# Experts and finish of a hybrid decoder layer in one block, with overlaid buffers and the expert rows loaded by SyncE and ScalarE

## The chip, the cores and the metric

One core of one Trainium2 chip runs the whole kernel in one launch. The metric is the device time in microseconds (us). TensorE (PE) multiplies matrices and transposes, VectorE (DVE) and ScalarE (ACT) do the elementwise work, GpSimd (POOL) and SyncE (SP) mostly issue DMAs here; ScalarE can issue them too. Each engine takes its instructions in program order and waits on semaphores.

## The reference

One layer of a decoder for 1024 prompt tokens and 8 decode tokens, in float32. Attention and merge come first; they take more than half of the time and are not changed. What matters is the end of the layer:

```
def channel_and_ple(x, p, g_moe, w_rg, b_rg, w_re, b_re, w_up, w_gate, w_down, g_ple, w_pg, w_pp):
    x = x + hier_moe(rmsnorm(x, g_moe), w_rg, b_rg, w_re, b_re, w_up, w_gate, w_down)
    gate = jax.nn.sigmoid(rmsnorm(x, g_ple) @ w_pg)
    return x + gate * (p @ w_pp)
...
y_prompt = rmsnorm(xp, g_final)
y_sample = rmsnorm(xs, g_final)
```

`hier_moe` sends each token to two of 32 experts; an expert computes `(silu(x @ w_gate) * (x @ w_up)) @ w_down` and the two results are added with weights.

## The kernel before

**Experts** (`experts`, L2426). Tokens are sorted by expert into blocks of 128 rows. A loop over pairs of blocks gathers the rows, loads the expert's weights (wg, wu, wd), splits weights and rows into a high and a low part, and multiplies with three products each. ScalarE copies the result of a block into `y` (L2620), and POOL scatters it into the DRAM tensor `ys` (L2740), which holds two rows per token. The semaphores `x_y_out[0]` and `x_y_out[1]` count landed scatters. At its end (`end`, L2509) SP loads w_pg over wg and wu for the finish.

**Finish** (`finish`, L2757), a block of its own, so all engines meet at a barrier before it. It goes over nine token tiles, which `at(n)` orders: turn 0 is the tile of 8 decode rows, turns 1 to 8 are the prompt tiles of 128 rows. A turn has these steps:

- `mixed` (DVE, L2967): h + w0*y0 + w1*y1, two instructions, with h from `h_kept` and the two expert rows y from `ys` in the buffer `y2`, which has room for two turns. It waits for `hs_in[t]` and `y_in[t % 2]`.
- `square`, `norm_mean`, `norm_root`, `norm_inv` (ACT and DVE): the scale of the norm.
- `turn` (PE, L2845), `turned` (DVE, L2987), `high_parts` (ACT, L2900), `low_parts` (DVE, L2993): transpose, multiply by g_ple, split.
- `gated_half` (PE), two halves of 24 matmuls, and `gate_out` (ACT, L2908), the sigmoid.
- `gated` (DVE, L3004 and L3007): times `pps` (p @ w_pp, kept in `pp_kept`), added to h.
- `last_square`, `last_mean`, `last_root`, `last_norm` (the last on DVE, L3036): the final norm into `yo`, counted by `yo_full`.

The order of each engine is written out by hand, with the turns overlapped. On VectorE one pass of the loop reads:

```
for v in range(1, TT - 1):
    turned(v + 1)
    low_parts(v + 1)
    if v + 2 < TT:
        mixed(v + 2)
    gated(v - 1)
    ...
    last_norm(v - 1)
```

SP loads h_kept and pps and stores the outputs (L2816 to L2820): it waits for `yo_full` of turn v, stores the turn, then loads pps for turn v + 2. POOL loads the expert rows into `y2` (L2831 to L2835): it waits until turn t - 2 has been mixed, then issues the two loads of turn t. POOL has nothing else to do there.

Of the kernel before, what the change touches and what calls it, by code (L numbers as in the profile page):

```python
# [19 lines left out]
P = 128  # L20
D = 1024
# [2404 lines left out]
def experts(nc, g):  # L2426
# [6 lines left out]
    with ctx:  # L2433
# [7 lines left out]
        sg, gs, hm = (sb(n, [P, FE]) for n in ("sg", "gs", "hm"))  # L2441
# [4 lines left out]
        G, U_ = ps("G", [P, FE]), ps("U", [P, FE])  # L2446
# [15 lines left out]
        Wd = g["w_down"].rearrange("a e (p k) f -> (a e) p k f", p=P)  # L2462
        block = ctx.enter_context(nc.Block())
# [24 lines left out]
        def _(sp):  # L2488
# [19 lines left out]

            def end(np_):  # L2509
                load_down(np_ * 2 - 1, 1, np_ - 1)  # L2510
                wpg = g["w_pg"].rearrange("a (p k) n -> (a p) k n", p=P)
                for c, (dst, cut, done) in enumerate(((wg, gl_full, wg_in), (wu, ul_full, wu_in))):
                    for half in range(2):
                        sp.wait_ge(cut, np_ * 4 + (half - 1))
                        sp.dma_start(dst[:, HALVES[half], :], wpg[:, HALVES[half], c * FE:(c + 1) * FE])\
                            .then_inc(done[half], 16)

# [73 lines left out]

        @block.scalar
        def _(act):
# [48 lines left out]
            def end(np_):  # L2642
# [10 lines left out]
                output(last, 1, np_ - 1)  # L2653

            passes(act, step, end)

# [66 lines left out]
        @block.gpsimd  # L2723
        def _(pool):
            def gather(n, b, it):
                need(pool, tpx_full, it * 2 + (b - 1))
                pool.tensor_copy(idx[:, 0, b:b + 1], from_token[:, bass.ds(n, 1)]).then_inc(idx_full, 1)
                pool.wait_ge(idx_full, n + 1)
                pool.sem_inc(gather_due, 1)
                pool.indirect_dma_start(x[:, b, :], None, xs[0:NT, :],  # L2730
                                        bass.IndirectOffsetOnAxis(ap=idx[:, 0, b:b + 1], axis=0), bounds_check=NT - 1, oob_is_err=False)\
                    .then_inc(x_in[b], 16)

            def scatter(n, b, it):
                need(pool, y_out[b], it * 16)
                pool.tensor_copy(idx[:, 1, b:b + 1], to_row[:, bass.ds(n, 1)]).then_inc(row_full, 1)
                pool.wait_ge(row_full, n + 1)
                pool.wait_ge(y_read, n * 2 + 2)
                pool.sem_inc(scatter_due, 1)
                pool.indirect_dma_start(ys[0:ASG, :], bass.IndirectOffsetOnAxis(ap=idx[:, 1, b:b + 1], axis=0),  # L2740
                                        y[:, b, :], None, bounds_check=ASG - 1, oob_is_err=False).then_inc(y_out[b], 16)

            def step(it, j):
                if not (isinstance(it, int) and it == 0):
                    gather(it * 2 + j, j, it)
                four = lag(it, j, 4)
                if four:
                    scatter(*four)

            def end(np_):  # L2750
                for back in range(4):
                    scatter(np_ * 2 - 4 + back, back % 2, np_ - 2 + back // 2)

            passes(pool, step, end)


def finish(nc, g, y_of):  # L2757


    ctx = ExitStack()  # L2760
    with ctx:
        sb = lambda n, s, d=F32: ctx.enter_context(nc.sbuf_tensor("f_" + n, s, d))
        sem = lambda n: ctx.enter_context(nc.semaphore("f_" + n))
        ps = lambda n, s: ctx.enter_context(nc.psum_tensor("f_" + n, s, F32))
        C = D // 2
        rows_landed = sem("rows_landed")
        h = g["u2"]
        at = lambda n: TT - 1 if n == 0 else n - 1
        hs_in = [sem(f"h_in{t}") for t in range(TT)]
        wpgh, wpgl = (g["x_wgh"], g["x_wuh"]), (g["x_wgl"], g["x_wul"])  # L2770
        freed = [g[n][:, :, :].rearrange("p k n -> p (k n)").rearrange("p (b n) -> p b n", b=4) for n in ("x_wg", "x_wu")]
        gp = sb("gp", [P, KD])
        gf = sb("gf", [P, D])
        y2 = sb("y2", [P, 2, 2, D])
        sq = g["x_x"][:, 0, :]
        st = sb("st", [P, 7, TT])
        near8, sig, _, yo = (freed[j][:, 2 * i:2 * i + 2, :] for j in range(2) for i in range(2))
        near8 = near8[0:DEC, 0, :]
        pps = sb("pps", [P, 2, D])
        raw = (g["x_wg"], g["x_wu"])  # L2780
        uT8 = sb("uT8", [P, KD, DEC])
        uT = g["x_x"][:, 1, :].rearrange("p (k n) -> p k n", k=KD)
        uTh, uTl = (sb(n, [P, 2, KD, P], F32R) for n in ("uTh", "uTl"))
        tp = ps("tp", [P, KD, P])
        gate = ps("gate", [P, D])
        gate8 = ps("gate8", [P, D])
        quads = sem("quads")
        gp_in, gf_in, ssq, mean, root, inv, tp_full, uT_full, uTh_full, uTl_full, \
            gate_full, sig_full, mix, h_full, ssq2, mean2, \
            root2, inv2, yo_full = map(sem, (  # L2790
                "gp_in", "gf_in", "ssq", "mean", "root", "inv", "tp_full", "uT_full", "uTh_full",
                "uTl_full", "gate_full", "sig_full", "mix", "h_full", "ssq2", "mean2", "root2", "inv2", "yo_full"))
        pps_in, y_out = ([sem(f"{n}{b}") for b in range(2)] for n in ("pps_in", "y_out"))
        y_in = g["pool_dma"][5:7]
        halves = sem("halves")
        wt, ys, ident = (g[n] for n in ("wt", "ys", "ident"))
        block = ctx.enter_context(nc.Block())

        @block.sync
        def _(sp):  # L2800
            sp.dma_start(gp[:, :], g["g_ple"].rearrange("a (p k) -> (a p) k", p=P)).then_inc(gp_in, 16)
            def load_h(t):
                sp.dma_start(h[0:rows(at(t)), at(t), :], g["h_kept"][at(t) * P:at(t) * P + rows(at(t)), :]).then_inc(hs_in[t], 16)

            def load_pps(t):
                sp.dma_start(pps[0:rows(at(t)), t % 2, :], g["pp_kept"][at(t) * P:at(t) * P + rows(at(t)), :]).then_inc(pps_in[t % 2], 16)

            load_h(0)
            load_h(1)
            load_pps(0)  # L2810
            sp.wait_ge(y_in[1], 32)
            sp.dma_start(gf[:, :], g["g_final"].unsqueeze(0).broadcast_to([P, D])).then_inc(gf_in, 16)
            load_pps(1)
            for t in range(2, TT):
                load_h(t)
            for v in range(TT):  # L2816
                sp.wait_ge(yo_full, v + 1)
                sp.dma_start(y_of(at(v)), yo[0:rows(at(v)), v % 2, :]).then_inc(y_out[v % 2], 16)
                if v + 2 < TT:
                    load_pps(v + 2)  # L2820
            for b in range(2):
                sp.wait_ge(y_out[b], 16 * len(range(b, TT, 2)))

        @block.gpsimd
        def _(pool):
            np_ = pool.value_load(g["meta_row"][0:1, 2:3], min_val=0, max_val=(MAXBLK + 1) // 2 - MINPAIR) + MINPAIR
            for b in range(2):
                pool.wait_ge(g["x_y_out"][b], np_ * 16)
                pool.sem_inc(rows_landed, 1)
            pool.wait_ge(rows_landed, 2)  # L2830
            for t in range(TT):  # L2831
                need(pool, mix, 2 * (t - 1))
                for c in range(2):
                    pool.dma_start(y2[0:rows(at(t)), t % 2, c, :], ys[c * NT + at(t) * P:c * NT + at(t) * P + rows(at(t)), :])\
                        .then_inc(y_in[t % 2], 16)  # L2835

        @block.tensor
        def _(pe):
            def turn(t):
                r = rows(at(t))  # L2840
                pe.wait_ge(mix, 2 * t + 2)
                need(pe, uT_full, t)
                by_k = h[:, at(t), :].rearrange("t (p k) -> t k p", k=KD)
                for k in range(KD):
                    last = pe.transpose(tp[:, k, 0:r], by_k[0:r, k, :], ident[0:r, 0:r])  # L2845
                last.then_inc(tp_full, 1)

            def decode_half(c):

                cols = slice(c * C, (c + 1) * C)  # L2850
                if c == 0:
                    pe.wait_ge(uT_full, 1)
# [359 lines left out]
```

## Time and profile before

| | us |
|---|---|
| median of 3 runs | 1881.11 (1879.85 to 1882.21) |
| the profiled execution | 1886.54 |
| its span, first to last instruction | 1884.6 |
| PE busy in the span | 1716.0 (91%) |
| DVE busy | 1111.8 (59%) |
| ACT busy | 934.7 (50%) |
| POOL busy | 203.0 (11%) |

Times in the rows are microseconds from the start of the span; a busy share is that of the whole span, with its quite different stages. The finish is the last 130 us or so of it. A timeline row gives the start, the time taken, the engine, the line, the operation, the tile written and the tiles read, the shape, the count, and in brackets how long the engine had been idle and what ended that. SPq stands for SP's issue of a DMA; the time it takes is that of the issue, not of the transfer.

### The profile page before, as it was taken

How to read it: one execution, taken by the hardware profiler on the slowest of the kernel's cores; microseconds unless marked ns; L12 is line 12 of the kernel's file. 1: busy time of each engine (PE TensorE's matmuls, PEld its weight loads, DVE VectorE, ACT ScalarE, POOL GpSimd, SP SyncE). 2: the span in 40 equal slices, each digit the busy share in tenths (PEclk: the TensorE clock that was granted, in tenths of full speed). 3: DMA queues.
4: the chain of work that ended last, by engine and by line, in shares of the span. 5: the costliest groups of instructions: out<-in, count | busy, mean ns of one | idle time of the engine just before them, and what ended most of it. 6: DMA issues, size and time to landing. Idle time of an engine off the chain costs nothing. (4 is left out here: it accounts for less than half of the span.)

```text
span 1884.6 us, 27080 instructions
## 1 busy us (share of the span) xinstructions
PE 1716.0 (91%) x9848; PEld 1466.8 (78%) x9848; DVE 1111.8 (59%) x1341; ACT 934.7 (50%) x1344; POOL 203.0 (11%) x294
## 2 busy tenths in 40 slices
PE   6999999989899997899589967999999999998597
PEld 6999999978787776677478755888888888887376
DVE  5111222145277766332465375999999999997466
ACT  5221111111365662436343136778787787876255
POOL 1000111130000000300000021311111111110100
PEclk9999999989999998899699978999999999998799
DMA  5443455455362203312665157999999999995542
GB/s 190 130 135 113 129 171 164 135 165 162 118 192 72 64 35 130 112 54 68 233 208 178 70 189 270 392 379 376 377 378 376 382 375 385 379 374 221 211 165 91
DMA packets 163495, 393.27 MB, mean 209 GB/s; under 512 B 21475, under 2 KB 105043, under 8 KB 142932
## 3 DMA queue, kind: packets, MB, share of 16 engines
q1 hardware_dynamic: 125444, 312.35, 46.7%
q10 hardware_dynamic: 22544, 43.80, 6.3%
q0 software_dynamic: 15424, 36.00, 6.0%
q8 instruction: 54, 0.88, 0.2%
q14 instruction: 29, 0.24, 0.0%
HBM read 335.84 MB, written 80.58 MB: 221 GB/s over the span
## 5 line engine op out<-in xcount | busy, mean ns | idle before, releaser
L2667 DVE TENSOR_TENSOR x_wgl<-x_wg,x_wgh 128x2048 fp32r<-128x2048 f32 x66 | 148.3, 2288 | 37.1 <-ACT x_wgh L2604 19.6
L2667 DVE TENSOR_TENSOR x_wul<-x_wu,x_wuh 128x2048 fp32r<-128x2048 f32 x66 | 148.2, 2288 | 18.4 <-ACT x_wuh L2604 18.4
L97 PE MATMUL p_acc<-uh,p_wl 128*128 128x344 f32 x480 | 156.9, 327 | 0.0
L2689 DVE TENSOR_TENSOR x_wdl<-u,x_wdh 128x1024 fp32r<-128x1024 f32 x128 | 148.2, 1220 | 11.5 <-ACT x_wdh L2610 11.5
L99 PE MATMUL p_acc<-uh,p_wh 128*128 128x344 f32 x480 | 153.8, 320 | 0.0
L98 PE MATMUL p_acc<-ul,p_wh 128*128 128x344 f32 x480 | 153.8, 320 | 0.0
L463 DVE COPY u<-p_turn 128x512 f32<-128x512 f32 x40 | 25.8, 686 | 185.2 <-PE p_turn L284 185.1
L2610 ACT ACTIVATE x_wdh<-u 128x1024 fp32r<-128x1024 f32 x128 | 124.9, 1059 | 0.0
L2604 ACT ACTIVATE x_wgh<-x_wg 128x2048 fp32r<-128x2048 f32 x64 | 119.1, 1915 | 0.6 <-DMA x_wg<-in_w_pg 0.6
L2604 ACT ACTIVATE x_wuh<-x_wu 128x2048 fp32r<-128x2048 f32 x64 | 118.6, 1906 | 0.0
L390 ACT ACTIVATE p_zc<-p_acc 128x344 f32<-128x344 f32 x60 | 27.3, 458 | 178.5 <-PE p_acc L99 174.7
L97 PE MATMUL x_Y<-x_wdh,x_hl 128*128 128x512 f32 x256 | 104.8, 409 | 3.8 <-DVE x_hl L2684 3.8
L97 PE MATMUL x_G<-x_wgh,x_xl 128*128 128x512 f32 x256 | 102.4, 400 | 6.1 <-DVE x_xl L2661 6.1
L97 PE MATMUL x_U<-x_wuh,x_xl 128*128 128x512 f32 x256 | 103.4, 404 | 0.0
L99 PE MATMUL x_G<-x_wgh,x_xh 128*128 128x512 f32 x256 | 102.4, 400 | 0.0
L98 PE MATMUL x_G<-x_wgl,x_xh 128*128 128x512 f32 x256 | 101.9, 398 | 0.0
L99 PE MATMUL x_Y<-x_wdh,x_hh 128*128 128x512 f32 x256 | 101.4, 396 | 0.0
L98 PE MATMUL x_Y<-x_wdl,x_hh 128*128 128x512 f32 x256 | 101.4, 396 | 0.0
L99 PE MATMUL x_U<-x_wuh,x_xh 128*128 128x512 f32 x256 | 101.2, 395 | 0.0
L98 PE MATMUL x_U<-x_wul,x_xh 128*128 128x512 f32 x256 | 101.0, 394 | 0.0
L97 PEld LDWEIGHTS p_acc<-uh,p_wl 128*128 128x128 f32 x480 | 90.8, 189 | 1.5 <-issue 0.3
L775 ACT ACTIVATE s_keep<-s_S,s_minus 128x512 f32<-128x512 f32 (+3 forms) x96 | 56.2, 585 | 69.7 <-PE s_S L681 57.0
(422 smaller groups left out, 4496.5 us busy)
## 6 DMA issues: line engine op xcount, KB each, us to landing
x_wg<-in_w_gate SPq DMA_DIRECT2D x64, 1024.0 KB, 7.4
x_wu<-in_w_up SPq DMA_DIRECT2D x64, 1024.0 KB, 7.7
u<-in_w_down SPq DMA_DIRECT2D x32, 2048.0 KB, 12.5
zT<-p_zc ACTq DMA_DIRECT2D x30, 516.0 KB, 3.4
p_w<-in_w_in SPq DMA_DIRECT2D x30, 512.0 KB, 5.4
ztok<-u POOLq DMA_DIRECT2D x20, 512.0 KB, 4.6
f_y<-ys POOLq DMA_DIRECT2D x16, 512.0 KB, 5.4
u<-in_x_prompt SPq DMA_DIRECT2D x13, 512.0 KB, 7.7
```

The source lines that it names most:

```text
L97: pe.matmul(out, w_low, m_high, start=first, stop=False)
L98: pe.matmul(out, w_high, m_low, start=False, stop=False)
L99: return pe.matmul(out, w_high, m_high, start=False, stop=last)
L390: act.activation(zc[:, b, s * NS:(s + 1) * NS], acc[b * NSPLIT + s][:, 0:NS], ACT.Copy).then_inc(zc_full, 1)
L463: dve.tensor_copy(zk[:, b, t0:t0 + m, :], tp[n][:, :, :]).then_inc(zk_full, 1)
L775: act.activation(keep[:, u % KB, cols], S[:, b, 0:n], ACT.Sigmoid, scale=-SCALE, bias=minus[:, p_ % 2, b:b + 1]).then_inc(sig_full, 1)
L2604: act.activation(wh[:, HALVES[half], :], w[:, HALVES[half], :], ACT.Copy).then_inc(full, 1)
L2610: act.activation(wdh[:, k, :], wd[:, b, k, :], ACT.Copy).then_inc(dh_full, 1)
L2667: dve.tensor_tensor(wl[:, s, :], w[:, s, :], wh[:, s, :], ALU.subtract).then_inc(full, 1)
L2689: dve.tensor_tensor(wdl[:, k, :], wd[:, b, k, :], wdh[:, k, :], ALU.subtract).then_inc(dl_full, 1)
```

## The change

Experts and finish become one function and one block, `experts_and_finish`, without a barrier between them. To fit, buffers share memory: `y2` lies over wdh, uTh and uTl over wdl, the two `pps` buffers over xh and xl, g_final over the tiles of the hidden layer (now one tile of three parts); in PSUM the transposes use the experts' `tpx`, the gate halves `Y[0]` and `Y[1]`, the decode gate the banks of G and U, which are now one tile. POOL's part of the finish is gone. SP's is now `last_rows`, called at the end of the experts' `end`; the expert rows of turns 0 and 1 are loaded half by SP and half by ScalarE, those of later turns by SP.

```diff
-def experts(nc, g):
+def experts_and_finish(nc, g, y_of):
...
+            def last_rows(np_):
+                sp.dma_start(gp[:, :], ...).then_inc(gp_in, 16)
...
+                def load_y(t):
+                    need(sp, mix, 2 * (t - 1))
+                    for c in range(1 if t < 2 else 2):
+                        sp.dma_start(y2[0:rows(at(t)), t % 2, c, :], ys[...]).then_inc(y_in[t % 2], 16)
+                load_h(0)
+                sp.wait_ge(u_full, np_ * 2)
+                load_pps(0)
+                load_pps(1)
+                sp.wait_ge(dl_full, np_ * (2 * KF) - KF)
+                load_h(1)
+                sp.wait_ge(hm_full, np_ * 2)
+                sp.dma_start(gf[:, :], ...).then_inc(gf_in, 16)
+                sp.wait_ge(dl_full, np_ * (2 * KF))
+                load_h(2)
+                for b in range(2):
+                    sp.wait_ge(g["x_y_out"][b], np_ * 16)
+                for t in range(3):
+                    load_y(t)
+                for t in range(3, TT):
+                    load_h(t)
+                load_y(3)
+                for v in range(TT):
+                    sp.wait_ge(yo_full, v + 1)
+                    sp.dma_start(y_of(at(v)), yo[...]).then_inc(sent[v % 2], 16)
+                    if v + 2 < TT:
+                        load_pps(v + 2)
+                    if v + 4 < TT:
+                        load_y(v + 4)
...
         @block.scalar
...
                 output(last, 1, np_ - 1)
+                for b in range(2):
+                    act.wait_ge(g["x_y_out"][b], np_ * 16)
+                for t in range(2):
+                    act.dma_start(y2[0:rows(at(t)), t, 1, :], ys[...]).then_inc(y_in[t], 16)
...
-        @block.gpsimd
-        def _(pool):
-            np_ = pool.value_load(...) + MINPAIR
-            for b in range(2):
-                pool.wait_ge(g["x_y_out"][b], np_ * 16)
-                pool.sem_inc(rows_landed, 1)
-            pool.wait_ge(rows_landed, 2)
-            for t in range(TT):
-                need(pool, mix, 2 * (t - 1))
-                for c in range(2):
-                    pool.dma_start(y2[0:rows(at(t)), t % 2, c, :], ys[...]).then_inc(y_in[t % 2], 16)
```

The steps of VectorE, TensorE and ScalarE in the finish keep their order.

**Place one, where the blocks meet.** In the kernel before POOL goes from its last scatter (L2740) over the block's end (L2433) to the loads of y:

```order
L2740 DMA ys<-x_y,x_idx 2064x1024
L2433 UNCONDITIONAL_BRANCH
L2824 UNCONDITIONAL_BRANCH
L2826 TENSOR_LOAD meta_row
L2826 ISA x2
L2828 ISA
L2834 DMA f_y<-ys 8x1024 x2
L2834 DMA f_y<-ys 128x1024 x16
```

In the changed kernel SP goes from its loads of w_pg (L2591) on to the finish's loads; `x_xh` and `x_xl` are now pps, `x_hidden` is g_final, `u` is h and `x_wdh` is y2:

```order
L2591 DMA x_wu<-in_w_pg 128x4x512 x2
L2545 DMA f_gp<-in_g_ple 128x8
L2547 DMA u<-h_kept 8x1024
L2550 DMA x_xh<-pp_kept 8x1024
L2550 DMA x_xl<-pp_kept 128x1024
...
L2547 DMA u<-h_kept 128x1024
L2569 REGISTER_ALU
L2555 DMA x_wdh<-ys 8x1024
L2555 DMA x_wdh<-ys 128x1024 x3
L2547 DMA u<-h_kept 128x1024 x6
L2555 DMA x_wdh<-ys 128x1024 x2
```

The loads of y have moved from POOL, behind a barrier, to SP, behind a wait for the scatters; h, pps and g_final for the first turns now stand ahead of them, the other six loads of h between those of turns 2 and 3. On ScalarE the other halves of turns 0 and 1 stand behind the last copy into `y`.

**Place two, the steady turns on SP.** Before, behind the loads of h:

```order
L2818 DMA out_y_sample<-x_wu 8x1024
L2806 DMA f_pps<-pp_kept 128x1024
L2818 DMA out_y_prompt<-x_wu 128x1024
L2806 DMA f_pps<-pp_kept 128x1024
L2818 DMA out_y_prompt<-x_wu 128x1024
```

Now:

```order
L2577 DMA out_y_sample<-x_wu 8x1024
L2550 DMA x_xh<-pp_kept 128x1024
L2555 DMA x_wdh<-ys 128x1024 x2
L2577 DMA out_y_prompt<-x_wu 128x1024
L2550 DMA x_xl<-pp_kept 128x1024
L2555 DMA x_wdh<-ys 128x1024 x2
```

Each store, which waits for the final norm of its turn, now has two loads of y behind it and behind the load of pps; there are five such pairs, for turns 4 to 8.

## Rows read from the trace of the kernel before

**Rows 1.** The page: its first line.
```profile
span 1884.6 us, 27080 instructions
```
**Rows 2.** Timeline of POOL: the last scatter, and the y loads of turn 4.
```profile
1745.91 0.98 POOL L2740 DMA_INDIRECT ys<-x_y,x_idx  x1 [16.47 <-ACT x_y L2620]
...
1788.66 1.05 POOL L2834 DMA_DIRECT2D f_y<-ys  x2 [10.76 <-DVE u L2967]
```
**Rows 3.** DMA issues from 1744 to 1752: count, median us to landing.
```profile
ys<-x_y,x_idx POOLq DMA_INDIRECT x1, 3.2
```
**Rows 4.** Chain of waits from 1752: start, us, what.
```profile
1752.08 0.06 issue
...
1753.94 0.59 POOL f_y L2834
...
1759.59 1.28 DVE u L2967
...
1762.46 0.52 POOL f_y L2834
1762.98 10.87 DMA f_y<-ys
```
**Rows 5.** Timeline of SP: loads of h, one store, one load of pps.
```profile
1762.80 3.99 SPq L2803 DMA_DIRECT2D u<-h_kept  x7
...
1808.06 0.34 SPq L2818 DMA_DIRECT2D out_y_prompt<-x_wu  x1
1808.44 0.43 SPq L2806 DMA_DIRECT2D f_pps<-pp_kept  x1
```
**Rows 6.** Timeline of DVE from the last expert block to mix 3.
```profile
1732.72 0.68 DVE L2678 TENSOR_TENSOR x_hm<-x_gs,x_U 128x512 f32<-128x512 f32 x1
...
1771.06 0.26 DVE L2980 RECIPROCAL f_st<-f_st 8x1 f32<-8x1 f32 x2 [0.29 <-ACT f_st L2894]
1773.95 2.61 DVE L2967 SCALAR_TENSOR_TENSOR u<-f_y,wt,u 128x1024 f32<-128x1024 f32 x2 [2.63 <-DMA f_y<-ys]
...
1785.76 2.60 DVE L2967 SCALAR_TENSOR_TENSOR u<-f_y,wt,u 128x1024 f32<-128x1024 f32 x2
```
**Rows 7.** Timeline of DVE in steady turns: mixes 4 and 5, two final norms.
```profile
1798.60 2.60 DVE L2967 SCALAR_TENSOR_TENSOR u<-f_y,wt,u 128x1024 f32<-128x1024 f32 x2
...
1806.75 1.28 DVE L3036 SCALAR_TENSOR_TENSOR x_wu<-u,f_st,f_gf 128x1024 f32<-128x1024 f32 x1
...
1811.49 2.60 DVE L2967 SCALAR_TENSOR_TENSOR u<-f_y,wt,u 128x1024 f32<-128x1024 f32 x2
...
1819.63 1.29 DVE L3036 SCALAR_TENSOR_TENSOR x_wu<-u,f_st,f_gf 128x1024 f32<-128x1024 f32 x1
```
**Rows 8.** The eight y loads (L2834) from 1788 to 1830.
```profile
DMA to landing us min/median/max: 3.8/4.5/5.6
```
**Rows 9.** Windows: length, busy us of PE, PEld, DVE, ACT, POOL, PEclk, DMA share, GB/s.
```profile
1736.50:1740.30 3.80, 3.80 (x10) 2.97 (x9) 3.47 (x2) 2.10 (x2) 0.00 (x0) 0.50 0.00 0
1741.00:1743.90 2.90, 2.90 (x13) 2.06 (x11) 0.32 (x1) 0.00 (x0) 0.00 (x0) 1.00 0.00 0
1795.15:1808.03 12.88, 12.39 (x58) 9.87 (x57) 9.04 (x12) 7.50 (x12) 1.05 (x2) 1.00 0.38 125
```
**Rows 10.** DMA issues from 1700 on: count, KB each, median us to landing.
```profile
f_y<-ys POOLq DMA_DIRECT2D x2, 32.0 KB, 3.8
...
f_gp<-in_g_ple SPq DMA_DIRECT2D x1, 4.0 KB, 1.8
```
**Rows 11.** DMA view from 1807 to 1815, 40 slices of 0.2 us, and one issue.
```profile
GB/s 0 0 0 0 0 0 0 0 0 266 369 471 369 410 389 184 205 266 348 307 287 287 430 410 205 41 0 0 0 0 0 0 0 0 0 0 0 0 0 0
...
f_pps<-pp_kept SPq DMA_DIRECT2D x1, 512.0 KB, 4.1
```
**Rows 12.** DMA view from 1765 to 1775.
```profile
DMA packets 1095, 4.01 MB, mean 401 GB/s; under 512 B 121, under 2 KB 121, under 8 KB 1093
```
**Rows 13.** DMA view from 1795 to 1803, 40 slices of 0.2 us.
```profile
GB/s 0 0 0 0 82 61 21 143 205 205 348 389 348 430 328 225 0 0 0 0 0 0 0 0 0 0 0 0 0 0 0 0 0 0 0 0 0 0 143 164
```

More of the change, by code:

```diff
@@ L2440, in experts @@
         xh, xl = (sb(n, [P, KD, P], F32R) for n in ("xh", "xl"))
-        sg, gs, hm = (sb(n, [P, FE]) for n in ("sg", "gs", "hm"))
+        hidden_parts = sb("hidden", [P, 3, FE])
+        gs, sg, hm = (hidden_parts[:, n, :] for n in range(3))
         wdh, wdl = (sb(n, [P, KF, D], F32R) for n in ("wdh", "wdl"))
@@ L2445, in experts @@
         tpx = ps("tpx", [P, KD, P])
-        G, U_ = ps("G", [P, FE]), ps("U", [P, FE])
+        both_ps = ps("GU", [P, 2, FE])
+        G, U_ = (both_ps[:, n, :] for n in range(2))
         tph = ps("tph", [P, KF, P])
@@ L2653, in end, with square @@
                 output(last, 1, np_ - 1)
-            passes(act, step, end)
+                for b in range(2):
+                    act.wait_ge(g["x_y_out"][b], np_ * 16)
+                for t in range(2):
+                    act.dma_start(y2[0:rows(at(t)), t, 1, :], ys[NT + at(t) * P:NT + at(t) * P + rows(at(t)), :])\
+                        .then_inc(y_in[t], 16)
+            passes(act, step, end)
+            def square(t):
+                r = rows(at(t))
+                act.wait_ge(mix, 2 * t + 2)
+                need(act, ssq, t)
+                need(act, ssq2, t - 3)
+                act.activation(sq[0:r, :], h[0:r, at(t), :], ACT.Square, accum_out=st[0:r, 0, t:t + 1]).then_inc(ssq, 1)
@@ new lines, in last_square @@
+            def last_square(v):
+                r = rows(at(v))
+                if v < TT - 1:
+                    act.wait_ge(h_full, 2 * v + 2)
+                    act.wait_ge(ssq, min(TT, v + 4))
+                    need(act, ssq2, v)
+                    act.activation(sq[0:r, :], h[0:r, at(v), :], ACT.Square, accum_out=st[0:r, 3, v:v + 1]).then_inc(ssq2, 1)
+                else:
+                    act.activation(st[0:r, 1, v:v + 1], st[0:r, 1, v:v + 1], ACT.Sqrt)
+                    for c in range(2):
+                        act.wait_ge(h_full, 2 * v + 2 * c + 2)
+                        act.activation(sq[0:r, c * C:(c + 1) * C], h[0:r, at(v), c * C:(c + 1) * C], ACT.Square,
+                                       accum_out=st[0:r, 3 + 3 * c, v:v + 1]).then_inc(ssq2, 1)
@@ new lines, in last_root @@
+            def last_root(v):
+                r = rows(at(v))
+                act.wait_ge(mean2, v + 1)
+                act.activation(st[0:r, 4, v:v + 1], st[0:r, 4, v:v + 1], ACT.Sqrt).then_inc(root2, 1)
+            square(0)
+            square(1)
+            high_parts(1)
+            norm_root(0)
+            norm_root(1)
+            act.wait_ge(gate_full, 2)
+            act.activation(near8, gate8[0:DEC, :], ACT.Copy).then_inc(quads, 1)
+            square(2)
+            norm_root(2)
@@ new lines, in _ @@
+            act.wait_ge(inv, 1)
+            act.wait_ge(quads, QUADS)
+            act.activation(sig[0:DEC, 0, :], near8, ACT.Sigmoid, scale=st[0:DEC, 2, 0:1]).then_inc(sig_full, 2)
+            for v in range(1, TT - 1):
+                gate_out(v, 0)
+                high_parts(v + 1)
+                if v + 2 < TT:
+                    square(v + 2)
+                gate_out(v, 1)
+                last_square(v - 1)
+                if v + 2 < TT:
+                    norm_root(v + 2)
+                last_root(v - 1)
@@ L2657, in _ @@
+            last_square(TT - 2)
+            last_root(TT - 2)
+            for c in range(2):
+                gate_out(TT - 1, c)
+            last_square(TT - 1)
+            last_root(TT - 1)
         @block.vector
@@ L2721, in _ @@
             passes(dve, step, end)
-        @block.gpsimd
-        def _(pool):
[L2725 to L2754, printed above, removed]
@@ L3068, in _, with gather, scatter, step @@
             for v in range(TT - 2, TT):
-                gated(v)
+                gated_row(v)
                 last_mean(v)
                 last_norm(v)
+        @block.gpsimd
+        def _(pool):
+            def gather(n, b, it):
+                need(pool, tpx_full, it * 2 + (b - 1))
+                pool.tensor_copy(idx[:, 0, b:b + 1], from_token[:, bass.ds(n, 1)]).then_inc(idx_full, 1)
+                pool.wait_ge(idx_full, n + 1)
+                pool.sem_inc(gather_due, 1)
+                pool.indirect_dma_start(x[:, b, :], None, xs[0:NT, :],
+                                        bass.IndirectOffsetOnAxis(ap=idx[:, 0, b:b + 1], axis=0), bounds_check=NT - 1, oob_is_err=False)\
+                    .then_inc(x_in[b], 16)
+            def scatter(n, b, it):
+                need(pool, y_out[b], it * 16)
+                pool.tensor_copy(idx[:, 1, b:b + 1], to_row[:, bass.ds(n, 1)]).then_inc(row_full, 1)
+                pool.wait_ge(row_full, n + 1)
+                pool.wait_ge(y_read, n * 2 + 2)
+                pool.sem_inc(scatter_due, 1)
+                pool.indirect_dma_start(ys[0:ASG, :], bass.IndirectOffsetOnAxis(ap=idx[:, 1, b:b + 1], axis=0),
+                                        y[:, b, :], None, bounds_check=ASG - 1, oob_is_err=False).then_inc(y_out[b], 16)
+            def step(it, j):
+                if not (isinstance(it, int) and it == 0):
+                    gather(it * 2 + j, j, it)
+                four = lag(it, j, 4)
+                if four:
+                    scatter(*four)
+            def end(np_):
+                for back in range(4):
+                    scatter(np_ * 2 - 4 + back, back % 2, np_ - 2 + back // 2)
+            passes(pool, step, end)
 def build(nc, g):
@@ L3175, in build @@
             listing.close()
-            experts(nc, g)
-            finish(nc, g, lambda t: yp[t, :, :] if t < QT else ysm)
+            experts_and_finish(nc, g, lambda t: yp[t, :, :] if t < QT else ysm)
             weights.close()
```

288 lines of the change are left out of this document (104 added, 184 removed).

## Prediction

> **What bounds the kernel now.** I read the chain of waits first, for the stretch in which the two blocks meet, then each engine's timeline there, then the DMA view of short stretches, because the change touches nothing ahead of the last expert tile. The span is 1884.6 us [rows 1]. The expert loop itself keeps its instructions, so all terms come from the last 140 us. "Turn" below is a token tile in the order of the finish: turn 0 is the 8 decode rows, turns 1 to 8 are the prompt tiles.
>
> At the meeting point the reader should see a gap. POOL issues the last scatter of expert rows at 1745.91 [rows 2], and it lands 3.2 us later [rows 3], at 1749.1. Yet the chain starts the finish only at 1752.08, its first y load on POOL starts at 1753.94, and VectorE's first mix (L2967) waits for that load until 1759.59 [rows 4]. Until then no engine does arithmetic. Further down the same chain a second load of expert rows takes 10.87 us, since POOL asked for it at 1762.46 [rows 4], while SP issued seven loads of h_kept from 1762.80 [rows 5]; VectorE stands 2.63 us for it at 1773.95 [rows 6].
>
> In the steady part one turn takes 12.88 us: the final norm (L3036) starts at 1806.75 and at 1819.63 [rows 7]. The chain runs through VectorE and ScalarE in turn. The y rows are no part of it: POOL asks for those of turn 4 at 1788.66 [rows 2], and they are mixed at 1798.60 [rows 7], 9.9 us later, while such a load lands in 3.8 to 5.6 us [rows 8]. TensorE is busy 12.39 of 12.88 us at a granted clock of 1.00, the 2.4 GHz level [rows 9]; it waits for VectorE's low parts each turn, so it is close behind but not the bound.
>
> **The change, part by part.** *Head: the block boundary goes.* SP and ScalarE wait for the scatters themselves and ask for the y rows at about 1749.2. The rows of turn 0 are 32 KB per request. A 4 KB request on SP landed in 1.8 us and the 32 KB ones on POOL in 3.8 us, with larger loads around them [rows 10]. I take 2.3, nearer to the SP row, because here nothing is in flight ahead of it: mix 0 starts at 1751.5 in place of 1759.59, **8.1 us earlier** (6.6 to 8.6 by the two ends). The rows of turn 1, two requests of 512 KB on two queues, are asked for at about 1749.6. The steady part has a store and a load of the same total: requests at 1808.06 and 1808.44 [rows 5], the second landing 4.1 us after its own [rows 11], so 4.5 us for the pair. That gives 1754.1, just as mix 0 ends (two of 1.28 us [rows 4]). Turn 1 adds no wait.
>
> *Turn 2.* Its y rows are asked for after mix 0, at 1754.1, and now stand ahead of the loads of h_kept on SP's own queue instead of beside them. With 0.5 us for the second request and the slowest landing of such a pair, 5.6 us [rows 8], they are there at 1760.2; VectorE gets there at 1771.32 (end of the row at 1771.06 [rows 6]) less 8.1, 1763.2. The 2.63 us wait goes: **2.6 us**. Next comes mix 3, at 1785.76 [rows 6] less 10.7, that is 1775.1. Its y rows are queued behind two y and six h requests, 5.2 MB with their own; at the 401 GB/s that the DMA engines gave in the busiest stretch [rows 12] that is 13.1 us, about 1768. No wait, 7 us to spare. Head and turn 2 together: **10.7 us less** (9.2 to 11.2).
>
> *Earlier loads of h, pps, g_ple and g_final.* They move into the experts' end, behind waits for the last readers of the overlaid buffers; the last of these is for hm, written from 1732.72 for 0.68 us [rows 6], 16 us ahead of the first use. SP waits there with nothing else queued that anyone needs before the scatters land. If that cover went, one 512 KB load of some 4 us would be due; I cost it at nothing. The overlays of PSUM and of the hidden tiles move no instruction: nothing.
>
> *Steady turns: the y loads move from POOL to SP, and this is the loss.* SP is in order. It now waits for the final norm of turn v, then issues the output store, the load of pps for turn v+2, and only then the two y requests of turn v+4. The buffer was free a whole turn earlier, which POOL used and SP does not. In the rows: the store is requested at 1808.06, pps at 1808.44 taking 0.43 us [rows 5], so the two y requests would start about 0.9 and 1.4 us after the store's. VectorE wants to mix at 1811.49 [rows 7], **3.43 us after the store's request**. Pps lands 4.48 us after that request. Behind it on the same queue come 1.05 MB; at 401 GB/s [rows 12], 2.6 us, which makes 7.1. The last slices of the store and load run at 205 and 41 GB/s [rows 11]; that tail would be filled, 0.2 us. So the y rows land 6.9 us after the store's request and VectorE stands **3.5 us**. This holds for turns 5 to 8. Turn 4 follows the decode rows' small store: in its stretch the data end in the sixteenth slice, at 1798.2 [rows 13], landing some 0.3 later; plus 2.6, less 0.2, is 1800.9 against 1798.60 [rows 7], **2.3 us**. Turns 4 to 8 are the five loads issued in that loop; 4 x 3.5 + 2.3 = **16.3 us more**.
>
> Nothing hides that wait. Behind it on VectorE stand the two mixes, the product with pps and the addition to h; ScalarE's square waits for the addition, the mean and root follow, then the final norm, and SP's next y requests wait for that norm. So each turn's delay is paid in full, 12.88 becoming some 16.4 us, and does not build up. TensorE gets longer pauses. Between 1736.5 and 1740.3, after it had mostly waited, its granted clock was 0.50, the 1.2 GHz level, and ten matmuls ran in 3.80 us; from 1741.0, at 1.00, thirteen in 2.90 [rows 9]. Such a stretch per turn would cost some 1.6 us of its time (3.80 less ten times 0.22), inside 3.5 us of new slack, so nothing.
>
> Bounds of the loss: below, a y pair that takes from its own first request (0.9) the 4.5 us of the store-and-load pair, as if nothing stood ahead: 5.4 less 3.43 is 2.0 per turn, 10.0 in all. Above, the pair takes its whole data time again behind pps, 3.4 us by the slices from 1808.8 to 1812.2 [rows 11]: 4.5 for four turns and 3.3 for turn 4, 21.3. The forecast lies between, nearer to the queue rows.
>
> The Trainium skill, DMA: Bandwidth & Descriptors, Rules for kernel authors, says to issue a DMA early and wait late, so that its fixed cost overlaps; the change does so at the head and the opposite in the steady turns. The same page's Anatomy of one DMA prices a load issued by GpSimd at about 2.0 us plus its bytes over 436 GB/s; for pps and both y parts that is an estimate of 5.6 us, a wait of 2.6 us per turn, and a time of 1883.4 instead of the sum below.
>
> **The sum.** 16.3 - 10.7 = +5.6 us (from -1.2 to +12.1 by the bounds). The profiled execution took 1886.54, 1.9 around its span, and would take 1892.1. The median of the three runs shown, 1881.11, is 5.4 below the profiled one; put onto it, the forecast is **1886.7**.
>
> **Rivals.**
> 1. *Even.* The y pair is not slowed by the store and pps ahead of it. For: the y pair on POOL lands in a median of 4.5 us [rows 8]. Against: the DMA engines are already filled for 3.4 us by store and pps [rows 11]. Wait of 2.0 per turn, -0.7 us, 1880.4. The skill's price named above falls in this band too.
> 2. *Faster.* As 1, and the y rows land as quickly as the fastest on record, 3.8 us [rows 8] after their first request: the place is the wait in front of L2967, the wait falls to 1.3 per turn, 6.5 in all, and the head wins: -4.2 us, 1876.9. It decides once y lands within 4.8 us of the store's request. Against: 2.1 MB would have to move in that time, 0.9 of it spent on requests, at over 500 GB/s, and no slice of the busy stretch holds that [rows 11].
> 3. *Worse.* The y pair pays the full pair time behind pps: 21.3 - 10.7 = +10.6 us, 1891.7. For: on one queue each load ramps up slowly, as the dip at 184 GB/s in the slices shows [rows 11].
> 4. *The scatter counts late.* If its landing were only seen when the old boundary opened, 1752.08, the head would give 5.1 and the change cost +8.6 us, 1889.7. Against: the landing of 3.2 us is the semaphore's own [rows 3].
>
> **How the numbers follow.** Forecast 0.60, rival 1 0.20, rival 2 0.08, rivals 3 and 4 0.06 each. About 0.2% (3.8 us) is what a measurement here tells from no change. The forecast's own spread, +2 to +10, puts a tenth of its chance within that. Slower: 0.54 + 0.12 = 0.66; within: 0.20 + 0.06 = 0.26; faster: 0.08. The range takes in the forecast, rival 1, rival 4 and the lower half of rival 3: 1879.5 to 1892.0.
>
> **What would show it.** In the changed profile VectorE's first mix should start near 1751.5 and mix 2 near 1763.2 without a wait; then five waits of VectorE for a DMA of y rows in front of the mix, the first near 2.3 and four near 3.5 us; five turns near 16.4 us, the others at 12.88; TensorE idle longer with no effect. The forecast is wrong if those waits are below 2.1 us on average (then the head wins) or above 4.3, or if mix 0 starts after 1753.

## The result, and the profile after

| | before | after |
|---|---|---|
| median, us (4 runs each) | 1880.48 (1879.81 to 1882.21) | 1893.58 (1890.67 to 1895.64) |
| ratio, 95% interval | | 1.0067 (1.005 to 1.0085) |
| profiled execution, us | 1886.54 | 1894.47 |

The change makes the kernel slower by 9.4 to 16.0 us (0.005 and 0.0085 of 1880.48), 1.6 us above the upper end of the predicted range by its median. The page's first line, and the start of the last scatter in the timeline of POOL:

```profile
span 1892.1 us, 27068 instructions
```
```profile
1742.06 0.98 POOL L3052 DMA_INDIRECT ys<-x_y,x_idx  x1 [15.68 <-ACT x_y L2740]
```

The spans cannot simply be subtracted. The last scatter starts at 1742.06 here and at 1745.91 in [rows 2], though the work ahead of it is the same; in the runs below it starts anywhere from 1739.6 to 1747.9, in unchanged expert code too. So I count from its landing, which is its start plus the 3.2 us that the DMA issues show in both kernels [rows 3]:

```profile
ys<-x_y,x_idx POOLq DMA_INDIRECT x1, 3.2
```

From there to the end of the span it is 1884.6 - 1749.11 = 135.5 us before and 1892.1 - 1745.26 = 146.8 after: **11.3 us more**.

**The head.** VectorE's timeline, mixes 0 to 3 (now L2929; the y rows lie in `x_wdh`):

```profile
1747.94 2.58 DVE L2929 SCALAR_TENSOR_TENSOR u<-x_wdh,wt,u 8x1024 f32<-8x1024 f32 x2 [9.83 <-DMA x_wdh<-ys]
1751.30 2.60 DVE L2929 SCALAR_TENSOR_TENSOR u<-x_wdh,wt,u 128x1024 f32<-128x1024 f32 x2 [0.78 <-DMA x_wdh<-ys]
...
1760.70 2.60 DVE L2929 SCALAR_TENSOR_TENSOR u<-x_wdh,wt,u 128x1024 f32<-128x1024 f32 x2 [0.29 <-issue]
...
1772.51 2.60 DVE L2929 SCALAR_TENSOR_TENSOR u<-x_wdh,wt,u 128x1024 f32<-128x1024 f32 x2
```

Mix 0 starts 2.68 us after the landing in place of 10.48 [rows 4], and the 2.63 us wait of [rows 6] in front of mix 2 is gone (0.29 of "issue" is left). Mix 2 starts 15.44 us after the landing in place of 24.84: **9.4 us gained**. The run e4 below, whose code is that of the kernel before as far as mix 3, has mix 2 at 24.17, so from single profiles the gain is known to some 0.7 us (8.7 to 9.4). New is a wait of 0.78 in front of mix 1, for a y load of 512 KB.

**The steady turns.** The same timeline, mixes 4 to 8 and the final norm between two of them:

```profile
1788.94 2.61 DVE L2929 SCALAR_TENSOR_TENSOR u<-x_wdh,wt,u 128x1024 f32<-128x1024 f32 x2 [3.50 <-DMA x_wdh<-ys]
...
1806.03 2.60 DVE L2929 SCALAR_TENSOR_TENSOR u<-x_wdh,wt,u 128x1024 f32<-128x1024 f32 x2 [4.12 <-DMA x_wdh<-ys]
...
1814.18 1.28 DVE L2998 SCALAR_TENSOR_TENSOR x_wu<-u,f_st,x_hidden 128x1024 f32<-128x1024 f32 x1
...
1823.10 2.61 DVE L2929 SCALAR_TENSOR_TENSOR u<-x_wdh,wt,u 128x1024 f32<-128x1024 f32 x2 [4.09 <-DMA x_wdh<-ys]
...
1840.43 2.61 DVE L2929 SCALAR_TENSOR_TENSOR u<-x_wdh,wt,u 128x1024 f32<-128x1024 f32 x2 [4.35 <-DMA x_wdh<-ys]
...
1857.55 2.60 DVE L2929 SCALAR_TENSOR_TENSOR u<-x_wdh,wt,u 128x1024 f32<-128x1024 f32 x2 [4.15 <-DMA x_wdh<-ys]
```

Five waits where [rows 7] had none: 3.50 + 4.12 + 4.09 + 4.35 + 4.15 = **20.2 us**. A turn takes 17.1 us from mix to mix, was 12.88. Less the 9.4 of the head this is 10.8 of the 11.3; the other 0.5 lies in small steps down to the end.

The chain of waits for one of these turns (start, us, what) reads as a closed loop:

```profile
1814.18 1.29 DVE x_wu L2998
...
1815.49 0.34 SPq L2577
...
1815.87 0.43 SPq L2550
...
1816.35 0.79 SPq L2555
...
1817.18 5.83 DMA x_wdh<-ys
...
1823.10 1.30 DVE u L2929
```

The final norm ends, SP issues the store, pps and the two y requests, the second y load takes 5.83 us, and only then can VectorE mix. In [rows 5] and [rows 7] the mix came 3.43 us after the store's request; here it is 1823.10 - 1815.49 = 7.61. The DMA view of the stretch from 1815 to 1824, 40 slices of 0.225 us, and the issue of pps from the stretch of the turn before (1798 to 1808):

```profile
GB/s 0 0 0 0 0 91 400 364 437 400 346 182 200 346 328 237 273 382 364 346 328 291 309 346 437 382 382 382 401 419 455 255 219 91 0 0 0 0 0 0
```
```profile
x_xl<-pp_kept SPq DMA_DIRECT2D x1, 512.0 KB, 4.4
```

The 2.1 MB of four transfers move without a gap for 28 slices, 6.3 us: some 330 GB/s on average. The forecast took the 401 of [rows 12] for the last half of it, the y pair. **TensorE** gets the longer pauses (two windows of one turn each; columns as in [rows 9]):

```profile
1798.40:1815.49 17.09, 14.06 (x58) 11.12 (x57) 9.14 (x12) 7.48 (x12) 0.00 (x0) 0.90 0.35 123
1815.49:1832.56 17.07, 14.07 (x58) 11.10 (x57) 9.14 (x12) 7.48 (x12) 0.00 (x0) 0.90 0.36 124
```

Its 58 instructions take 14.06 us where they took 12.39, at a mean granted clock of 0.90 in place of 1.00. It still waits for VectorE's low parts each turn, 2.87 us in the first of these windows, and a turn is 4.2 us longer than before, which is VectorE's wait and hardly more; so this costs nothing.

### The profile page after: what moved, and what is told of

The parts are those of the page before. It is cut to its first block and busy times, and to the rows that moved or that the text cites. A ratio compares the mean times of both kernels' runs of the same rounds, so it can differ in the third digit from the quotient of the medians.

```text
span 1892.1 us, 27068 instructions
## 1 busy us (share of the span) xinstructions
PE 1726.2 (91%) x9848; PEld 1475.8 (78%) x9848; DVE 1113.6 (59%) x1341; ACT 934.1 (49%) x1344; POOL 182.4 (10%) x276
## 5 line engine op out<-in xcount | busy, mean ns | idle before, releaser
L97 PE MATMUL x_GU<-x_wgh,x_xl 128*128 128x512 f32 x256 | 103.0, 402 | 6.1 <-DVE x_xl L2861 6.1
L97 PE MATMUL x_GU<-x_wuh,x_xl 128*128 128x512 f32 x256 | 103.5, 404 | 0.0
L99 PE MATMUL x_GU<-x_wgh,x_xh 128*128 128x512 f32 x256 | 102.8, 402 | 0.0
L98 PE MATMUL x_GU<-x_wgl,x_xh 128*128 128x512 f32 x256 | 102.4, 400 | 0.0
L99 PE MATMUL x_GU<-x_wuh,x_xh 128*128 128x512 f32 x256 | 101.2, 395 | 0.0
L98 PE MATMUL x_GU<-x_wul,x_xh 128*128 128x512 f32 x256 | 101.0, 395 | 0.0
L99 PEld LDWEIGHTS p_acc<-uh,p_wh 128*128 128x128 f32 x480 | 90.9, 189 | 0.0
```

The source lines that it names most:

```text
L97: pe.matmul(out, w_low, m_high, start=first, stop=False)
L98: pe.matmul(out, w_high, m_low, start=False, stop=False)
L99: return pe.matmul(out, w_high, m_high, start=False, stop=last)
```

## The experiments

Two theories had to be told apart. **Lateness**: the y request of turn v+4 is made a turn too late, behind the final norm, and whatever queue carries it, VectorE waits for its landing. **Queue**: the loss comes from y rows on SP's queue behind store and pps, where POOL's queue would have let them through. A third question was the size: how the wait is made up. All times of a table row are from that kernel's profile, with the landing 3.2 us after the start of its last scatter, except the median and its ratio to the kernel before, run on the same chip.

| kernel | mix 0 after landing | mix 1 waits | mix 2 after landing | sum of waits, mixes 4 to 8 | landing to end | median | ratio (95%) |
|---|---|---|---|---|---|---|---|
| before | 10.48 | 0 | 24.84 | 0 | 135.5 | | |
| after | 2.68 | 0.78 | 15.44 | 20.2 | 146.8 | 1893.58 | 1.0067 (1.005 to 1.0085) |
| e1_turn_earlier | 2.77 | 0.46 | 15.22 | 0 | 125.9 | 1872.15 | 0.9948 (0.9936 to 0.996) |
| e5_pool_steady | 2.73 | 0.67 | 15.38 | 0 | 126.1 | 1872.10 | 0.9953 (0.9938 to 0.9967) |
| e6_pool_late | 2.77 | 0.37 | 15.12 | 21.2 | 147.4 | 1894.53 | 1.0071 (1.0054 to 1.0087) |
| e4_before_late | 10.21 | 0 | 24.17 | 21.1 | 156.7 | 1900.81 | 1.0097 (1.0081 to 1.0113) |
| e3_y_before_pps | 2.83 | 0 | 14.85 | 15.1 | 141.3 | 1890.89 | 1.0054 (1.0037 to 1.007) |
| e2_y_first | 2.62 | 0 | 14.64 | 10.5 | 136.2 | 1883.53 | 1.0011 (1.0001 to 1.0021) |
| e8_y_alone | 2.77 | 0 | 14.80 | 8.8 | 134.9 | 1887.86, one run | |
| e7_one_queue | 2.63 | 0.46 | 15.08 | 0 | 125.7 | 1871.25 | 0.9947 (0.9931 to 0.9962) |
| e9_loads_late | 3.25 | 2.68 | 17.91 | 0 | 128.6 | 1876.27 | 0.9972 (0.9962 to 0.9981) |
| e10_two_blocks_sp | 7.42 | 2.45 | 23.21 | 0 | 133.9 | 1879.93 | 0.9994 (0.9985 to 1.0004) |

**e1_turn_earlier: the same y requests on the same queue, behind a store and pps as before, one turn earlier.**

```diff
                 load_y(3)
+                load_y(4)
...
-                    if v + 4 < TT:
-                        load_y(v + 4)
+                    if v + 5 < TT:
+                        load_y(v + 5)
```

> The changed kernel, except that SP asks for the expert rows one turn earlier (turn v+5 instead of v+4 behind the store of turn v, turn 4 up front). Lateness theory: the five waits of VectorE for y rows (20.2 us in the changed kernel) vanish altogether, steady turns go back to 12.9 us, and only the gain of the head is left: 9 to 10 us less than the kernel before, about 1871. Queue theory (SP's one in-order queue, shared with stores and pps, is the cost, whenever the request is made): waits of 1 us or more per turn stay, and the time is within 4 us of the kernel before or above it.

Its timeline of SP and of VectorE:

```profile
1794.99 0.34 SPq L2578 DMA_DIRECT2D out_y_prompt<-x_wu  x1
1795.38 0.43 SPq L2550 DMA_DIRECT2D x_xl<-pp_kept  x1
1795.85 1.32 SPq L2555 DMA_DIRECT2D x_wdh<-ys  x2
```
```profile
1785.54 2.60 DVE L2930 SCALAR_TENSOR_TENSOR u<-x_wdh,wt,u 128x1024 f32<-128x1024 f32 x2
1798.43 2.60 DVE L2930 SCALAR_TENSOR_TENSOR u<-x_wdh,wt,u 128x1024 f32<-128x1024 f32 x2
1811.33 2.60 DVE L2930 SCALAR_TENSOR_TENSOR u<-x_wdh,wt,u 128x1024 f32<-128x1024 f32 x2
```

SP issues the same store, pps and y pair in the same times, yet no bracket stands behind the mixes, and they are 12.89 us apart. The rows asked for at 1795.85 are not those of the mix at 1798.43 but of the next one, 15 us on. All five waits go, and with them the whole loss: 20.9 us less from landing to end than the changed kernel. What remains is the head's gain, 9.6 us. TensorE's window for one turn, beside the two above:

```profile
1794.96:1807.87 12.91, 12.31 (x58) 9.86 (x57) 9.07 (x13) 7.50 (x12) 0.00 (x0) 1.00 0.46 164
```

The clock is back at 1.00: the lower one was a result of the wait.

**e5_pool_steady and e6_pool_late: the requests of turns 3 to 8 go back to POOL, in time, and late.** In e5 SP's `load_y(3)` and `load_y(v + 4)` go, and `mixed` waits for `late_in` from turn 3 on; POOL, behind its last scatters, has

```diff
+                for t in range(3, TT):
+                    pool.wait_ge(mix, 2 * (t - 1))
+                    for c in range(2):
+                        pool.dma_start(y2[...], ys[...]).then_inc(late_in[t % 2], 16)
```

> The changed kernel's one block with its head, but POOL asks for the y rows of turns 3 to 8 as soon as their buffer is free, as in the kernel before. Lateness theory: no wait in the steady turns, and the gain of the head alone, 9 to 10 us below the kernel before, the same within 2 us as SP asking one turn earlier (1872.2). If SP's queue were better or worse than POOL's in itself, the two would differ by more than that.

and e6 adds to it

```diff
                     pool.wait_ge(mix, 2 * (t - 1))
+                    if t > 3:
+                        pool.wait_ge(yo_full, t - 3)
```

> The changed kernel's one block, but the y rows of turns 3 to 8 are asked for by POOL, for turns 4 to 8 after the final norm of turn t-4. Lateness theory: about the changed kernel's time, 9 to 14 us above the kernel before, waits of 3.5 to 4.3 us per turn. Queue theory (SP's serial issue of store, pps and y costs 0.9 us ahead of the first y request): waits 1 us or more shorter than the changed kernel's 4.2, and the time at most 7 us above the kernel before.

VectorE in e5, and SP, POOL and VectorE in e6, one turn:

```profile
1812.46 2.60 DVE L2930 SCALAR_TENSOR_TENSOR u<-x_wdh,wt,u 128x1024 f32<-128x1024 f32 x2
```
```profile
1813.99 0.34 SPq L2577 DMA_DIRECT2D out_y_prompt<-x_wu  x1
1814.37 0.43 SPq L2551 DMA_DIRECT2D x_xh<-pp_kept  x1
```
```profile
1814.50 1.05 POOL L3071 DMA_DIRECT2D x_wdh<-ys  x2 [16.52 <-DVE x_wu L2999]
```
```profile
1821.72 2.61 DVE L2930 SCALAR_TENSOR_TENSOR u<-x_wdh,wt,u 128x1024 f32<-128x1024 f32 x2 [4.21 <-DMA x_wdh<-ys]
```

POOL in time is as good as SP in time (126.1 and 125.9). POOL late is as bad as SP late: four waits of 4.21 to 4.62 behind a first of 3.31. In these rows POOL's first request starts 0.51 us after the store's, ahead of SP's place for it (0.86), and still the mix comes 7.73 us after the store's request, against 7.61. So **the queue theory falls**. The rows fit four 512 KB transfers that take their time together, on one queue or two. The Trainium skill, DMA: Bandwidth & Descriptors, Issuing engines are not separate DMA queues, says that DMAs of SyncE, ScalarE and GpSimd run on the same 16 DMA engines and interleave, so that more issuers save only the time of issuing; these runs agree, 21.2 us of waits on POOL beside 20.2 on SP.

**e4_before_late: the lateness alone, in the kernel before.**

```diff
                 need(pool, mix, 2 * (t - 1))
+                if t > 3:
+                    pool.wait_ge(yo_full, t - 3)
```

> The kernel before, two blocks, y loads on POOL, with one wait added: POOL asks for the y rows of turns 4 to 8 only after the final norm of turn t-4, as SP does in the changed kernel. Lateness theory: VectorE waits some 3.5 to 4.3 us in front of each of the five mixes, and the time is 17 to 21 us above the kernel before, 1898 to 1902, though neither block nor queue is changed. Queue theory: POOL has its own queue and nothing ahead of the request, so the waits stay under 2 us each and the time rises by less than 10 us.

```profile
1796.08 2.61 DVE L2969 SCALAR_TENSOR_TENSOR u<-f_y,wt,u 128x1024 f32<-128x1024 f32 x2 [3.66 <-DMA f_y<-ys]
1813.39 2.60 DVE L2969 SCALAR_TENSOR_TENSOR u<-f_y,wt,u 128x1024 f32<-128x1024 f32 x2 [4.33 <-DMA f_y<-ys]
```

The two rows are mixes 4 and 5 in VectorE's timeline. One added wait on POOL, with the two blocks and everything else as before, makes the same five waits, 21.1 us, and costs 21.2 from landing to end (18.6 by the medians). It is enough by itself.

**e3, e2 and e8: what the wait is made of.** SP's loop in the order store, y, pps (e3); y, store, pps (e2); and y, then a wait for its landing, then store and pps (e8):

```diff
                     sp.wait_ge(yo_full, v + 1)
+                    if v + 4 < TT:
+                        load_y(v + 4)
+                        sp.wait_ge(y_in[v % 2], 32 * ((v + 4) // 2 + 1))
                     sp.dma_start(y_of(at(v)), ...)
                     if v + 2 < TT:
                         load_pps(v + 2)
-                    if v + 4 < TT:
-                        load_y(v + 4)
```

This is e8; e2 lacks the wait for `y_in`, and e3 has the y load between the store and `load_pps`.

> The changed kernel, with the late y requests between the store and the load of pps. With the y pair ahead of everything the wait was 2.1 to 2.4 us in turns 5 to 8, behind store and pps 4.1 to 4.4. If store and pps cost the y rows alike (each 0.5 MB of the same engines), the wait lies in the middle, 3.0 to 3.4 us; if the store costs little because it goes the other way, it stays at 2.2 to 2.6; if pps costs little, it is near 4.0.

> The changed kernel, with SP asking for the y rows ahead of the store and of pps, still only after the final norm. Lateness theory with the size that the prediction gave to what stands ahead: the pair lands some 5.0 us after the first request, the wait is about 1.7 us per turn instead of 4.2, five turns make some 8.5, and the time is 1 us below to 1 us above the kernel before. If the 16 engines simply share all 2.1 MB whatever the order (volume theory), the wait stays at 3.5 us or more per turn and the time is 8 us or more above the kernel before.

> The changed kernel, with the late y requests first and SP issuing store and pps only once the y rows have landed: what a y pair takes with nothing else in flight. The prediction took 4.5 us for such a pair, from a store and a load together: then the wait is near 1.2 us per turn. If a pair of loads takes 5.1 to 5.8 us by itself, whatever is behind it, the wait stays at 1.8 to 2.4 us, as with the y rows first and the others behind.

Mix 6 in VectorE's timelines of e3, e2 and e8, and SP in e8 ahead of that mix:

```profile
1822.43 2.60 DVE L2929 SCALAR_TENSOR_TENSOR u<-x_wdh,wt,u 128x1024 f32<-128x1024 f32 x2 [2.94 <-DMA x_wdh<-ys]
```
```profile
1814.11 2.60 DVE L2929 SCALAR_TENSOR_TENSOR u<-x_wdh,wt,u 128x1024 f32<-128x1024 f32 x2 [2.15 <-DMA x_wdh<-ys]
```
```profile
1821.52 2.60 DVE L2930 SCALAR_TENSOR_TENSOR u<-x_wdh,wt,u 128x1024 f32<-128x1024 f32 x2 [1.79 <-DMA x_wdh<-ys]
```
```profile
1816.21 0.80 SPq L2555 DMA_DIRECT2D x_wdh<-ys  x2
1821.44 0.34 SPq L2580 DMA_DIRECT2D out_y_prompt<-x_wu  x1
```

Means over turns 5 to 8: the pair alone 1.73 us; with store and pps behind it 2.26 (+0.5); with the store ahead 3.04 (+0.8); with pps ahead too, as in the changed kernel, 4.18 (+1.1). Of the last two steps 0.38 and 0.48 are the later request, since store and pps take that long to issue ahead of it; the rest, some 0.4 and 0.65, I put down to the DMA engines shared with them; no run shows that by itself. So even a y pair with nothing beside it, asked for behind the final norm, lands late: SP gets on at 1821.44, 5.23 us after the first request at 1816.21 (4.77 to 5.51 over the five pairs), where VectorE wants them after 3.43. No order of SP's loop behind the final norm does without the wait. Of the expectations, e3 falls in its middle case; e2 refutes the volume theory but waits 2.26 where 1.7 was expected, 10.5 us in all for 8.5; e8's mean of 1.73 lies between its two cases, 1.2 and 1.8 to 2.4. e2 comes out within what can be told from the kernel before (1.0011); e8 was run once, so only its profile counts here.

**e7_one_queue and e9_loads_late: which parts of the head bring the gain.** Both are e1 with one part undone. e7 loads all y rows by SP:

```diff
-                    for c in range(1 if t < 2 else 2):
+                    for c in range(2):
...
-                for b in range(2):
-                    act.wait_ge(g["x_y_out"][b], np_ * 16)
-                for t in range(2):
-                    act.dma_start(y2[...], ys[...]).then_inc(y_in[t], 16)
```

> SP asking one turn earlier (the version at 1872.2), with the y rows of turns 0 and 1 all on SP, none on ScalarE. If the two queues only save issue time, mix 0 starts 0.3 to 0.5 us later after the landing of the scatter and mix 1 waits at most 0.5 us more; the time is the same within 1.5 us. If each queue moves its rows by itself, mixes 0 and 1 come 1.5 us or more later together, and the time follows.

e9 issues the early loads of h, pps and g_final only once the scatters have landed, between the y loads:

```diff
+                for b in range(2):
+                    sp.wait_ge(g["x_y_out"][b], np_ * 16)
                 load_h(0)
-                sp.wait_ge(u_full, np_ * 2)
+                load_y(0)
+                load_h(1)
+                load_y(1)
                 load_pps(0)
                 load_pps(1)
...
                 load_h(2)
+                sp.dma_start(gf[:, :], ...).then_inc(gf_in, 16)
+                load_y(2)
```

> SP asking one turn earlier (the version at 1872.2), with the loads of h, pps and g_final that the change moved ahead of the scatters put back behind them, among the first y loads. The cover theory of the prediction: a load of some 4 us comes due in front of mixes 1 and 2; mix 1 waits 1 to 3 us longer than its 0.5, part of it returned by mix 2, and the time is 1 to 4 us above 1872.2. If the earlier loads bring nothing, the first three mixes stand as they did.

Mix 1 in VectorE's timeline, e7 and then e9, and SP's first y request in e9:

```profile
1751.94 2.61 DVE L2925 SCALAR_TENSOR_TENSOR u<-x_wdh,wt,u 128x1024 f32<-128x1024 f32 x2 [0.46 <-DMA x_wdh<-ys]
```
```profile
1753.53 2.60 DVE L2927 SCALAR_TENSOR_TENSOR u<-x_wdh,wt,u 128x1024 f32<-128x1024 f32 x2 [2.68 <-DMA x_wdh<-ys]
```
```profile
1745.48 0.27 SPq L2555 DMA_DIRECT2D x_wdh<-ys  x1
```

The second queue brings nothing that shows: 0.46 at mix 1 with one queue as in e1 with two, 125.7 and 125.9 to the end. The early loads bring some 2.7 us (128.6 against 125.9), 4.1 by the medians of runs on two chips: without them the y rows of turn 1 share the engines with loads of h and pps.

**e10_two_blocks_sp: the y rows of turns 0 and 1 first, by SP, with the boundary kept.** In the kernel before SP's part of the finish starts with

```diff
+            np_ = sp.value_load(...) + MINPAIR
+            for b in range(2):
+                sp.wait_ge(g["x_y_out"][b], np_ * 16)
+            load_y(0, 0)
+            load_y(0, 1)
             load_h(0)
+            load_y(1, 0)
+            load_y(1, 1)
             load_h(1)
             load_pps(0)
...
-            for t in range(TT):
+            for t in range(2, TT):
```

where the last two lines are POOL's loop, and `load_y` is a function of SP's for one of the two parts; `mixed` waits for these loads in turns 0 and 1.

> The kernel before with its two blocks and its barrier, but SP asks for the y rows of turns 0 and 1 first thing in the finish, ahead of h and pps; POOL keeps turns 2 to 8. It splits the head's gain of 7.8 us at mix 0 into the barrier and the loads behind it. If half of it is the barrier (the finish opens 3.0 us after the scatter has landed, and SP still has to read the block count), mix 0 starts some 6 to 7 us after the landing, against 10.5 before and 2.7 in the changed kernel, and the time is 3 to 5 us below the kernel before. If nearly all of it is the barrier, mix 0 stays at 9 us or more after the landing and the time is the same within 2 us.

Mixes 0 to 2 in its timeline of VectorE, and SP's first y request:

```profile
1752.86 2.58 DVE L2981 SCALAR_TENSOR_TENSOR u<-f_y,wt,u 8x1024 f32<-8x1024 f32 x2 [14.51 <-DMA u<-h_kept]
1757.89 2.60 DVE L2981 SCALAR_TENSOR_TENSOR u<-f_y,wt,u 128x1024 f32<-128x1024 f32 x2 [2.45 <-DMA u<-h_kept]
1768.65 2.60 DVE L2981 SCALAR_TENSOR_TENSOR u<-f_y,wt,u 128x1024 f32<-128x1024 f32 x2 [1.65 <-DMA u<-h_kept]
```
```profile
1749.69 0.68 SPq L2813 DMA_DIRECT2D f_y<-ys  x2
```

This missed: I thought 3 to 5 us could be had so, and it is 1.6 from landing to end, and nothing that can be measured (0.9994). Mix 0 does come 3 us earlier. But SP asks for the first y rows only at 1749.69, 4.25 us after the landing at 1745.44, since the boundary, g_ple and the block count stand ahead; in e9 it asks 0.46 after (1745.48, landing 1745.02). And h is now loaded behind the boundary together with y: a load of h ends the wait of all three mixes, 2.45 and 1.65 us in front of mixes 1 and 2. The late loads of h alone would not undo the gain: e9 has them too, in one block, and keeps 6.9 us of e1's 9.6 (135.5 - 128.6). So most of the gain comes with the boundary gone, and some 2.7 us with the early loads. This split is rough, since e9 and e10 also differ in the order of their loads; early loads of h with the boundary kept were not tried.

## Why the prediction was too low

- **The place and the sign were right, the size was not.** The loss is the wait in front of the mix for late y requests, and only that: it goes with the lateness (e1, e5), and comes with it alone (e4). From landing to end the change cost 11.3 us, where the sum had 5.6: 3.9 of the difference lies in the steady turns, 1.3 at the head, 0.5 in small steps. The median, 1893.58, is 6.9 above the forecast of 1886.7; the other 1.1 lies between the profiles and the medians.
- **The step that failed is the term of the steady turns**, 16.3 us, which measured 20.2. For turns 5 to 8 I put the landing 6.9 us after the store's request and it was 7.5, the mix 7.6. For turn 5 pps landed 0.38 + 4.4 = 4.8 after the store's request, where I had 4.48; the y pair then took another 2.8 where I had 2.4, with 2.6 at 401 GB/s and 0.2 taken off for a filled tail. So the rate was nearly right for the pair (1.05 MB in 2.8 us is some 380 GB/s); the 0.2 off did not show, and pps came 0.3 later. Why it did stays open: pps landed 4.1 us after its request in the kernel before [rows 11], 4.4 here with the y pair behind it, but 4.6 in one turn of e8 with nothing behind it. The slices above dip to 182 and 237 while store and pps move, as in [rows 11], and I priced the tail and not the dips. For turn 4 the wait was 3.50 against 2.3, 1.2 of the 3.9 us; that one was not taken apart.
- **The head** gave 9.4 where I had 10.7. Mix 0 came 2.68 after the landing (I had 2.4), mix 1 waits 0.78 where I had none, and 0.29 of issue stands in front of mix 2. The middle one is the same mistake in small: I gave the pair of turn 1 the 4.5 us of a store and a load, and a pair of loads alone, on one queue, took 4.77 to 5.51 us in e8.
- **Rival 3** came nearest in amount, with 21.3 us of waits, and 10.6 in all against the 11.3 of the profile. Its reason is not borne out: it has the pair take 3.4 us behind pps, and it took 2.8, nearer to the forecast's 2.4; and it lays that to one queue, where e6, with the pair on POOL's queue, waits as long. Its total comes near by luck, since its head of 10.7 was too large as well. I gave it 0.06 and held the forecast to be "nearer to the queue rows", but those rows hold two transfers, not four. **Rival 1** priced the pair as if nothing stood ahead of it, 2.0 a turn, and e8 shows that price (1.73, and 134.9 to the end against 135.5); but store and pps do stand ahead. **Rival 2** wanted 1.3 a turn, less than the pair alone takes on average. **Rival 4** is out: SP's first y request goes out at 1745.32, right at the landing.
- **The price from the Trainium skill.** The Trainium skill, DMA: Bandwidth & Descriptors, Anatomy of one DMA, gave the estimate of 2.6 us a turn, by a price that it states for loads issued by GpSimd; 4.2 is what the turns show, so the measurement decides. The Trainium skill's rule to issue early and wait late, in Rules for kernel authors of the same page, agrees with the runs at both ends: 2.7 us at the head (e9), and all 20.2 us of waits in the turns (e1).
- **Costs put at nothing.** The early loads show no cost: the last two scatters start 17.07 us apart with them, and 17.08 in e9 without. They are worth 2.7 us (e9). TensorE's slower stretch, 1.67 us a turn where I had 1.6, lies inside its pause, as argued.
- **What stays open.** By the medians the change costs 12.6 us (0.0067 of 1880.48), by the profiles 11.3; the interval holds both. Up to 0.7 us of that may be the one profile of the kernel before, whose mix 2 comes that much later after the landing than in e4; the rest can't be told from one profile each. Why the last scatter starts up to 8 us apart in these profiles was not studied.

The version to keep is e1: one block, early loads, and the y request a turn ahead, 1872.15 us, 0.9948 of the kernel before. The ScalarE loads can go from it without loss (e7).

## What to carry to other kernels

When a load moves to another engine's queue, ask first what that engine waits for ahead of it: the request inherits that wait, and if the wait is the end of the loop's own chain, what the chain does not cover of the load's time joins the chain each turn: here 4.2 us, of the 7.6 from the store's request to the mix. Price such a load by all that is asked for in the same burst, stores among it, with the time that such a burst is seen to take: here some 330 GB/s over the four transfers, where a long busy stretch of loads showed 401. And judge a change with a gain and a loss part by part: here the 9 us or so of the head were real, and were had once SP asked for the y rows one turn earlier.

## What was unexpected

- A pair of 512 KB loads alone on one queue took 4.77 to 5.51 us from its first request to the next instruction behind it (e8), more than a store and a load of the same size, 4.5 [rows 5, 11].
- The first of two y requests behind store and pps takes 0.79 us to issue on SP (1.31 for the pair), where in e8, with nothing ahead, the whole pair takes 0.80, and POOL's pair 1.05; it did not matter to the landing (e6).
- With pauses of 2.9 us per turn TensorE's mean granted clock falls from 1.00 to 0.90, between the 1.2 and the 2.4 GHz level, and its 58 instructions take 1.7 us more.
